# Both full attentions with stationary values, the division ahead of the turn, and dilated scores, bias and index products in another form

**Trace summary.** The page is one execution under the profiler, slowest core; times in us unless marked ns, Lnnn a source line. Parts: engine busy times, 40 slices in busy tenths (PEclk is TensorE's granted clock), DMA queues, the critical chain, the costliest instruction groups (busy, mean ns, idle before and its releaser), DMA issues.

```text
span 2462.2 us, 31117 instructions
## 1 busy us (share of the span) xinstructions
PE 2399.6 (97%) x11644; PEld 1914.1 (78%) x11644; DVE 984.3 (40%) x1627; ACT 971.2 (39%) x1611; POOL 913.0 (37%) x757
## 2 busy tenths in 40 slices
PE   7999999999998999999999999999999999999998
PEld 6776787555556898899987878888878887888887
DVE  3276545878884233354334631111221224211113
ACT  3343533656653343343444342221344444322223
POOL 4432241424442433313333135444432322455442
PEclk9999999999999999999999999999999999999999
DMA  5421146899982423312223123333232221333332
GB/s 175 167 66 55 35 133 245 332 387 390 380 336 103 140 71 101 105 50 69 87 90 101 35 69 95 95 102 92 86 115 85 69 69 35 103 97 92 102 90 90
DMA packets 210220, 316.17 MB, mean 128 GB/s; under 512 B 20624, under 2 KB 140176, under 8 KB 200256
## 3 DMA queue, kind: packets, MB, share of 16 engines
q1 hardware_dynamic: 202368, 301.89, 35.9%
q0 software_dynamic: 7744, 12.76, 1.6%
HBM read 300.81 MB, written 22.71 MB: 131 GB/s over the span
## 4 chain that ended last, share of the span: by engine, by line
PE 85%; issue 4%; DVE 3%; DMA 3%; ACT 2%; POOL 2%; SPq 0%; DVEq 0%; ACTq 0%; POOLq 0%
PE bank L872 21%; PE bank L874 20%; PE bank L873 20%; PE bank L1313 4%; DMA w_ring<-in_w_gate 2%; PE bank L1470 2%; POOL w_low L3032 2%; PE bank L1492 2%; PE bank L1125 2%; PE bank L1297 2%; PE bank L1292 2%; PE bank L911 2%; PE bank L1104 1%; PE bank L1115 1%; PE bank L1479 1%
## 5 line engine op out<-in xcount | busy, mean ns | idle before, releaser
L3032 POOL TENSOR_TENSOR w_low<-raw,w_high 128x512 fp32r<-128x512 f32 x568 | 748.7, 1350 | 1221.2 <-ACT w_high L1730 1189.3
L872 PE MATMUL bank<-h_high,w_high 128*128 128x512 f32 x1088 | 432.2, 397 | 2.3 <-DVE h_low L2297 2.3
L874 PE MATMUL bank<-h_high,w_low 128*128 128x512 f32 x1088 | 424.2, 390 | 0.0
L873 PE MATMUL bank<-h_low,w_high 128*128 128x512 f32 x1088 | 423.7, 389 | 0.0
L1730 ACT ACTIVATE w_high<-raw 128x2048 fp32r<-128x2048 f32 x145 | 277.0, 1910 | 291.4 <-PE bank L874 278.4
L872 PE MATMUL bank<-w_high,h_high 128*128 128x512 f32 (+2 forms) x832 | 331.3, 398 | 10.7 <-ACT qk L2065 4.7
L874 PE MATMUL bank<-w_high,h_low 128*128 128x512 f32 (+2 forms) x832 | 312.5, 376 | 0.0
L873 PE MATMUL bank<-w_low,h_high 128*128 128x512 f32 (+2 forms) x832 | 312.4, 375 | 0.0
L872 PEld LDWEIGHTS bank<-h_high,w_high 128*128 128x128 f32 x1088 | 204.3, 188 | 51.3 <-DVE h_low L2297 6.1
L874 PEld LDWEIGHTS bank<-h_high,w_low 128*128 128x128 f32 x1088 | 204.2, 188 | 43.3
L873 PEld LDWEIGHTS bank<-h_low,w_high 128*128 128x128 f32 x1088 | 204.5, 188 | 39.8
(11 more groups left out here) (374 smaller groups left out, 3430.9 us busy)
## 6 DMA issues: line engine op xcount, KB each, us to landing
raw<-in_ffn_w_gu SPq DMA_DIRECT2D x88, 512.0 KB, 4.6
raw<-in_a_w_in SPq DMA_DIRECT2D x72, 512.0 KB, 4.7
w_ring<-in_w_gate SPq DMA_DIRECT2D x35, 1024.0 KB
w_ring<-in_w_up SPq DMA_DIRECT2D x35, 1024.0 KB
w_ring<-in_w_down SPq DMA_DIRECT2D x35, 1024.0 KB, 7.7
raw<-in_ffn_w_down SPq DMA_DIRECT2D x40, 512.0 KB, 4.6
raw<-in_w_in SPq DMA_DIRECT2D x34, 512.0 KB, 4.6
raw<-in_b_w_in SPq DMA_DIRECT2D x24, 512.0 KB, 4.9
```

The source lines that it names most:

```text
L872: pe.matmul(out, sta[0], mov[0], start=start, stop=False)
L873: pe.matmul(out, sta[0], mov[1], start=False, stop=False)
L874: return pe.matmul(out, sta[1], mov[0], start=False, stop=stop)
L3032: last = pool.tensor_tensor(out=w_low[:, slot, cols], in0=raw[:, slot, cols], in1=w_high[:, slot, cols].bitcast(F32), op=ALU.subtract)
```

**Old kernel.**

| | before |
|---|---|
| median of 3 runs | 2469.59 us (2465.23 to 2470.81) |
| the profiled execution | 2463.99 us |
| its span | 2462.2 us |
| PE busy | 2399.6 us (97%) |
| PE weight loads (PEld) busy | 1914.1 us (78%) |
| VectorE (DVE) busy | 984.3 us (40%) |
| ScalarE (ACT) busy | 971.2 us (39%) |
| granted TensorE clock | 0.995 of 2.4 GHz, mean |
| PE's share of the chain that ended last | 85% |

**Task.**

```python
# block one: 8 heads of 64, the keys picked by an index score, T5 bias by distance
rel = relu(einsum('bqhd,bsd->bqhs', qi, k_idx))          # index scores
index = einsum('bqhs,bqh->bqs', rel, wi)                 # the largest are picked
bias = rel_bias[t5_bucket(dist)]
p = softmax(where(valid, scores + bias, -inf), axis=-1)
o = einsum('bqhk,bqkr->bqhr', p, c_sel)
# block two, layer one: three dilated patterns, 16 heads of 64
p = exp(s - m); den = sum(p)
o = einsum('bcnhij,bcnjhd->bcnihd', p / den, vb)
# block two, layer two ("fox"): 16 heads of 64, causal, with decay
s = einsum('bihd,bjhd->bhij', qi, k) * scale + ci[..., None] - ck[:, :, None, :]
p = softmax(where(causal, s, NEG_INF), axis=-1)
o = einsum('bhij,bjhd->bihd', p, vf)
```

**Change tried.** In both full attentions the values become the stationary operand (128 by 64), and the turned probabilities (128 columns) move. Two heads write the two halves of the output's partitions, alternating instruction pairs, so the output comes out already turned. The division moves: each unit's probabilities are multiplied by the reciprocal of their row sum, on VectorE, ahead of their turn. The transposes of the attention's output are gone; its split into high and low reads the product's bank or a VectorE copy of it. A pair's value products now come at the start of the next pair, and VectorE takes both score units of a pair before it divides either. In the dilated attention two units' scores are issued alternately, one on each half of the contraction rows. The bias rows become F32R products over 128 rows (high and low parts stacked, the rest zero). The low index product reads all 128 rows. Left out below: declarations, the renaming of the routing's semaphores, the second load of the buckets, loops that call `pair` for `unit`.

```diff
                 pe.wait_ge(band_copied, 2 * h)
             else:
-                pe.wait_ge(band_vec_loaded, 32)
                 pe.wait_ge(relb_wide_done, 1)
-            pe.matmul(SB[0][:, 0:T], relb_wide[:, h, :], onehot[:, 0:T], start=True, stop=True)
-            pe.matmul(SB[1][:, 0:P], relb_wide[:, h, :], onehot[:, T:BAND], start=True, stop=True)\
+            pe.matmul(SB[0][:, 0:T], relb_wide[:, h, :], onehot_r[:, 0:T], start=True, stop=True)
+            pe.matmul(SB[1][:, 0:P], relb_wide[:, h, :], onehot_r[:, T:BAND], start=True, stop=True)\
               .then_inc(band_psum, 1)
 
 
@@ -1034,7 +1032,7 @@
             out, cols, k = SB[unit % 2], slice(qt * P, (qt + 1) * P), (qt + 1) * P
 
             pe.matmul(out[:, 0:k], q_[:, cols], ki_high[:, 0:k], start=True, stop=False)
-            pe.matmul(out[:, 0:k], q_[rows, cols], ki_low[rows, 0:k], start=False, stop=True).then_inc(ix_scores, 1)
+            pe.matmul(out[:, 0:k], q_[:, cols], ki_low[:, 0:k], start=False, stop=True).then_inc(ix_scores, 1)
 
         unit = 0
         for i in range(4):
...
@@ -1117,24 +1115,26 @@
                 last.then_inc(at_turned, 1)
 
             def times_values(u):
+
                 qt, h = divmod(u, heads)
-                pe.wait_ge(at_copied, base + u + 1)
-                if h == 0 and qt >= 2:
+                pe.wait_ge(at_copied, base + u + 2)
+                if h == 0 and tile0 + qt >= 2:
                     pe.wait_ge(at_done, tile0 + qt - 1)
                 for kt in range(qt + 1):
-                    last = pe.matmul(G[qt % 2][:, h * DH:(h + 1) * DH], pt_[:, u % deep, kt * P:(kt + 1) * P],
-                                     v_[:, kt, h * DH:(h + 1) * DH], start=(kt == 0), stop=(kt == qt))
-                if h == heads - 1:
+                    for i in range(2):
+                        last = pe.matmul(G[qt % 2][DH * i:DH * i + DH, h // 2 * P:(h // 2 + 1) * P],
+                                         v_[:, kt, (h + i) * DH:(h + i + 1) * DH], pt_[:, i, kt * P:(kt + 1) * P],
+                                         start=(kt == 0), stop=(kt == qt))
+                if h == heads - 2:
                     last.then_inc(at_out, 1)
 
             def pair(u):
+                if u:
+                    times_values(u - 2)
                 turn_probs(u)
-                if u >= 1:
-                    times_values(u - 1)
                 turn_probs(u + 1)
                 if u + deep < units:
                     scores(u + deep)
-                times_values(u)
 
             scores(0)
             for u in range(0, units, 2):
...
                     mov = (u_high[:, k, :], u_low[:, k, :]) if b % 2 == 0 else (h_high[:, k, :], h_low[:, k, :])
                     last = pass3(G[PJ_BANK[b][m]][:, :], (wh[:, k, cc], wl[:, k, cc]), mov, k == 0, k == 3)
                 last.then_inc(pj_out, 1)
-                if b == 0 and m < 2:
-
-                    pe.wait_ge(at_done, NT)
-                    pe.wait_ge(at_copied, 32)
-                    for c in (2 * m, 2 * m + 1):
-                        turn([o_tok[:, t, c * P:(c + 1) * P] for t in range(NT)])
         phase_mark()
         phase_mark()
 
...
             units = NT * per_tile
 
             def scores(u):
-                t, q = divmod(u, per_tile)
+
                 if u >= 2:
-                    pe.wait_ge(at_read, unit0 - 32 + u - 1)
-                for e in range(hu):
-                    h = first_head(q, hu) + 2 * e
-                    rows = slice(DH * (h % 2), DH * (h % 2) + DH)
-                    q_ = dqT[rows, h // 2, t * P:(t + 1) * P]
-                    keys = ([t, t - 1] if t else [0, 0]) if g == 0 else [t]
-                    for z, kt in enumerate(keys):
-                        o = (e * len(keys) + z) * P
-                        last = pe.matmul(SB[u % 2][:, o:o + P], q_, dkT[rows, h // 2, kt * P:(kt + 1) * P],
-                                         start=True, stop=True)
-                last.then_inc(at_scores, 1)
+                    pe.wait_ge(at_read, unit0 - 32 + u)
+                for i in range(4):
+                    for w in (u, u + 1):
+                        t, q = divmod(w, per_tile)
+                        keys = ([t, t - 1] if t else [0, 0]) if g == 0 else [t]
+                        e, z = divmod(i, len(keys))
+                        h = first_head(q, hu) + 2 * e
+                        rows = slice(DH * (h % 2), DH * (h % 2) + DH)
+                        last = pe.matmul(SB[w % 2][:, i * P:(i + 1) * P], dqT[rows, h // 2, t * P:(t + 1) * P],
+                                         dkT[rows, h // 2, keys[z] * P:(keys[z] + 1) * P], start=True, stop=True)
+                        if i == 3:
+                            last.then_inc(at_scores, 1)
 
             def turn_probs(u):
                 pe.wait_ge(at_prob, unit0 + u + 1)
@@ -1494,12 +1489,14 @@
                 if q == per_tile - 1:
                     last.then_inc(at_out, 1)
 
-            def unit(u):
+            def pair(u):
                 turn_probs(u)
+                turn_probs(u + 1)
                 if u + 2 < units:
                     scores(u + 2)
                 if u >= 1:
                     times_values(u - 1)
+                times_values(u)
 
             if v < 5:
                 project(v + 1, 0)
...
             else:
                 steps = [lambda g=g, i=i: out_fox(g, i) for g in range(16) for i in range(out_group(g)[3])]
-            rest = attend(96 + 16 * r, 28 + NT * r, fqT[r % 2], fkT[r % 2], fV[r % 2], fsc, fPT, diagonal,
+            rest = attend(96 + 16 * r, 32 + 16 * r, 28 + NT * r, fqT[r % 2], fkT[r % 2], fV[r % 2], fsc, fPT, diagonal,
                           steps, FOX_STEPS if r < 3 else OUT_STEPS, QUAD, chunk[0])
             for step in rest[:len(rest) // 2] if r == 3 else rest:
                 step()
             pe.wait_ge(at_done, 28 + NT * (r + 1))
             pe.wait_ge(at_copied, 96 + 16 * (r + 1))
-            for m in range(2):
-                turn([fo_tok[:, t, m * P:(m + 1) * P] for t in range(NT)])
         for step in rest[len(rest) // 2:]:
...
         for i in range(2, 8):
             empty_fox(0, i)
             fox_blocks(0, i)
+        def fox_high(r, t):
+
+            act.wait_ge(at_out, 28 + NT * r + t + 1)
+            act.activation(o_high[:, 2 * r:2 * r + 2, t * P:(t + 1) * P],
+                           G[t % 2][:, 0:2 * P].rearrange("p (m q) -> p m q", m=2), ACT.Copy).then_inc(at_high, 1)
+
...
         mul(ws_t[:, :, :], src[:, :].rearrange("p (g i) -> p g i", g=4),
             cst[:, C_TRI:C_TRI + P].unsqueeze(1).broadcast_to([P, 4, P])).then_inc(turn_free, 1)
-        dve.wait_ge(band_vec_loaded, 32)
-        dve.tensor_copy(relb_wide[:, :, :], relb[:, :].unsqueeze(2).broadcast_to([32, HH, P]))\
-           .then_inc(relb_wide_done, 1)
+        dve.wait_ge(band_vec_loaded, 48)
+        bias_rows = relb[:, :].unsqueeze(2).broadcast_to([32, HH, P])
+        step(dve.tensor_copy(relb_wide[0:32, :, :], bias_rows))
+        sub(relb_wide[32:64, :, :], bias_rows, relb_wide[0:32, :, :].bitcast(F32))
+        dve.tensor_copy(onehot_r[0:64, :], onehot[:, :]).then_inc(relb_wide_done, 1)
         dve.wait_ge(act_step, 1)
         step(dve.reciprocal(rstd[:, :], rms[:, :]))
...
 
                 dve.tensor_tensor_reduce(sc_[:, u % 3, 0:k], S3[u % deep][:, 0:k], bias(t, h, k), 1.0, -TAKEN,
                                          ALU.add, ALU.min, nmx[:, u:u + 1]).then_inc(at_max, 1)
-                if h == 1 and t:
-                    tile_end(t - 1)
-
-            for u in range(NT * heads):
-                unit(u)
+
+            def normal(u):
+
+                k = (u // heads + 1) * P
+                dve.wait_ge(at_prob, base + u + 1)
+                step(dve.reciprocal(rinv[:, u:u + 1], rsum[:, u:u + 1]))
+                dve.tensor_scalar(sc_[:, u % 3, 0:k], sc_[:, u % 3, 0:k], rinv[:, u:u + 1], None, ALU.mult)\
+                   .then_inc(at_norm, 1)
+
+            def beside(u):
                 for i in groups[u] if groups else ():
                     between(i)
+
+            for u in range(0, NT * heads, 2):
+                unit(u)
+                unit(u + 1)
+                beside(u)
+                normal(u)
+                normal(u + 1)
+                if u and u % heads == 0:
+                    tile_end(u // heads - 1)
+                beside(u + 1)
             tile_end(NT - 1)
-            for i in groups[NT * heads] if groups else ():
-                between(i)
+            beside(NT * heads)
 
         dve.wait_ge(toep_loaded, 16 * HH)
         def beside(i):
...
                 dve.wait_ge(gm_high, g + 1)
                 sub(u_low[:, g, :], uT[:, g, :], u_high[:, g, :].bitcast(F32)).then_inc(g_done, 1)
 
-        attend(0, 0, sc, lambda t, h, k: toep[:, h, T - k:T], o_tok, PICKS, beside)
+        def tile_out(t):
+
+            dve.wait_ge(at_out, t + 1)
```

(99 more changed lines are left out.)

23 lines of the change are left out of this document (11 added, 12 removed).

**Estimate beforehand.** TensorE, through the pace of its narrow instructions, was taken to bound the kernel. Savings of 53 us on its path, less new waits of 6 to 8 and 1 to 3 us, gave about 44 us: 2426 us, range 2400 to 2456.

**Outcome.** The edit saved 1.6% of the run time.

The changed kernel takes 2429.81 us (median of 4 runs, 2427.72 to 2433.85), beside 2469.72 us before (2465.23 to 2470.81). The ratio is 0.9844, with a 95% interval of 0.9826 to 0.9861, so the change gains about 40 us. Their spans differ by 30.5 us, so sizes are taken from medians and places from the traces.

A forecast was written before the change was run, and what follows sets the result against it.

The forecast's parts named there:

- The dilated scores: Dilated attention: scores alternating between two halves fall from 137 to 95 ns on 512 records, about 21 us gained.
- The bias rows: Bias products: the wide half takes 9.0 us and should lose some 6 us as F32R.
- The low index product: Index products on TensorE: the change saves about 2 us.
- The value products and the output turns: Full attentions: 480 value records fall from 136 to about 95 ns, about 19 us; output transposes go, about 5 us.
- The division's waits: VectorE's divisions ahead of the turns: 6 to 8 us of new TensorE waits in the first attention, 1 to 3 us elsewhere.
- Beside the fox attention VectorE has room: Fox attention: VectorE has room for the divisions; only 1 to 3 us of new waits at turns outside the first attention.
- The other side: Full attentions: output halves don't overlap, value products gain nothing, division waits pass the remaining gain: 2480 us; slower had chance 0.05.

**Why the prediction came out near, with misses that cancelled.**

Predicted were 2426 us in a range of 2400 to 2456 us; measured were 2429.8 us, a gain of 39.9 us where 44 had been summed. That the total is so near is luck. The main cause of the gain is what stands beside the full attentions: with the full attentions left as they were and only the dilated scores, bias rows and low index product changed, the kernel took 2429.5 us. With only the full attentions changed it took 2470.7 us against 2468.4 us, a ratio of 1.0009 (0.9999 to 1.0018). The sum came out near because two misses cancelled: about 10 us too little for the other parts, about 15 us too much for the full attentions.

**The dilated scores, 21 us forecast, 23.3 us measured.** The mechanism was right: instructions that alternate between the two halves of the contraction rows overlap. The pace was mis-sized at 95 ns a record. In most groups it went from 135 to 68 ns between starts, a full halving, which is about 30 us over the stage (from 66.3 to 36.5 us, the time between these groups' starts and those of the next, summed over the dilated stretch). Some was lost again, as TensorE now waits 5.4 us in total for ScalarE's probabilities (2.7 us before) and 3.4 us for a low part at the last pattern's start, and a longer stretch at the lower clock follows there (below). With only the dilated attention changed, the four runs lay between 2438.6 and 2448.7 us, so the 23.3 us are known to some 4 us.

**The bias rows, 6 us forecast, about 6.7 us by difference.** The kernel with dilated scores, bias rows and index product changed beat the one with the dilated part alone by 15.7 us, of which the index product alone gives 9.0 us. This difference is as uncertain as the 23.3 us. By place the traces show somewhat less: from the first to the last bias product 50.6 us before and 43.5 us after, but the first comes 2.7 us later and TensorE waits 1.7 us for the prepared rows, so 4.4 us arrive.

**The low index product, 2 us forecast, 9.0 us measured.** This step failed. I costed a 64-row product among 128-row ones by the duration of its own record, 498 against 389 ns. The starts of its neighbours come late too, 0.39 us for each of 24. With that product alone changed to read all 128 rows the kernel took 2459.1 us against 2468.1 us.

**The value products and the output turns, 24 us forecast, 16.7 us measured.** With the division left out, the changed kernel took 2412.8 us, 16.7 us less than the kernel with the full attentions as they were (2429.5 us). The over-estimate comes in part from reading 136 ns a record as the pace of before (busy time by count). Every short group's busy time ends in a tail under the next group. Between starts those products took 104 ns before and 71 ns after in the fox attention (33.3 and 22.7 us for 320), so 33 ns a record were won and not the forecast 41, from 136 to 95. Output halves do overlap, as forecast, but where a unit has only one key tile there is nothing to win: two groups of 2 records before took 0.17 to 0.19 us each, one group of 4 takes 0.37 us. And of the 10.6 us that the fox attention's products won only some 3.5 us arrived in its stretch (211.5 us with the full attentions as they were, 208.0 us with the division left out). One loss is seen: at each round's end the last pair's value products wait for the copy of its turned probabilities, 3.8 us in total.

**The division's waits, 7 to 11 us forecast, 17.0 us measured.** With the division left out of both full attentions, so that their outputs are not divided, the changed kernel took 17.0 us less. This term was mis-sized most, and with it the net of the full attentions: 13 to 17 us forecast, nothing measured. The place was right. The first attention lost 13.1 us of it (93.0 us with the division, 79.9 us without), in the stretch where VectorE also picks keys. VectorE's own work grew by 16.9 us there, near the 14 forecast; what failed is how little of it was to reach TensorE. It is a matter of VectorE's work, at least in part: with the division it is busy 90 to 94% of the first three query tiles, 65.4 us, which is more than the 59.9 us that they take without. With the picks moved behind the divisions, the same work in another order, the kernel took 2431.7 us, no less than the changed kernel. "Beside the fox attention VectorE has room" was wrong in effect: VectorE was busy 88 of 212 us there and TensorE still lost 4.3 us, because a share of busy time does not say how long one division takes when a turn waits for it. The stall that recurs in the first three rounds, in the changed kernel's order of time:

```profile
1964.32 5.22 POOL L3057 TENSOR_TENSOR w_low<-raw,w_high 128x512 fp32r<-128x512 f32 x4 [10.09 <-ACT w_high L1722]
...
1965.07 0.77 DVE L2477 TENSOR_SCALAR fsc<-fsc,rinv 128x384 f32<-128x384 f32 x1
...
1965.94 1.23 DVE L2477 TENSOR_SCALAR fsc<-fsc,rinv 128x384 f32<-128x384 f32 x1
```

and the wait behind it, on TensorE:

```profile
1967.23 0.55 PE L1113 MATMUL bank<-cst,fsc 128*128 128x128 f32 x3 [0.79 <-DVE fsc L2477]
```

The two divisions take 0.77 and 1.23 us while GpSimd splits weights beside them; the same form takes 0.42 us whenever GpSimd is idle. That pair of units lasts 6.03 us against 4.93 us before and 4.87 us with the division left out, in three rounds alike, and in the fourth round one pair takes 7.03 instead of 6.06 us. These four stalls, 4.4 us, are the fox attention's whole loss to the division. The later pairs of a round gain only 0.34 us each, so one such stall eats three pairs' gain.

**The other side.** It was to come from output halves that do not overlap, ending at 2480 us. They overlap, so that condition never came. The cost of the division alone took the full attentions' gain away, but not more.

**What to carry to other kernels.**

Read a narrow instruction's pace between starts, in the order of time: busy time by count overstates short groups, and a record's own duration hides what a lone instruction of another tile shape costs its neighbours. Products on the two halves of the array are worth issuing alternately in long runs, and here reading all 128 rows, filled or zero, was cheaper than a lone product on 64. Before work moves from behind a product into the chain ahead of it (here a division for each unit in place of one for each tile), time that chain with its instructions as long as they are when the neighbours are busy; a light engine is no proof of a short wait. And read the engine's share by tile and not over the stage, since 85% of a stage was 94% of one of its tiles.

**What was unexpected on the chip.**

**VectorE's division and GpSimd.** In the changed kernel the multiplication by the reciprocal took 0.29, 0.35, 0.42 and 0.49 us for 128, 256, 384 and 512 columns in all 66 cases without GpSimd beside it, and 0.43 to 1.32 us in the 30 cases beside it. The maximum over a bank and one SBUF tile took 0.56 us for 384 columns either way. The Trainium skill, "SBUF — State Buffer", in the section "SBUF: two separate sides", says that GpSimd and VectorE share one pair of ports, that the one that starts first holds it for its whole instruction, and that this concerns VectorE's instructions with two SBUF inputs or in a two-port mode. By that rule, the trace agrees: the maximum, with one SBUF input and one from the bank, is not slowed, and the multiplication, which is, takes 0.067 us for each further 128 columns where the maximum takes 0.13 us. The 30 cases took 19.1 us more than such instructions take alone, 3.7 us of it in the first attention and 15.4 us in the fox attention. No run here moved GpSimd's work away, so the share of this in the 17.0 us stays open.

**The granted clock after gaps.** At the last pattern of the dilated attention the changed kernel's TensorE is granted half its clock, the 1.2 GHz level, for some 14 us (stretches of 4 us; columns: stretch and its length, busy time of PE, PEld, DVE, ACT and POOL, granted clock, DMA share and GB/s):

```profile
1304.00:1308.00 4.00, 2.41 (x14) 1.60 (x12) 0.00 (x0) 2.64 (x7) 0.00 (x0) 1.00 0.77 260
1308.00:1312.00 4.00, 1.43 (x9) 1.25 (x10) 2.14 (x4) 2.28 (x3) 2.62 (x3) 0.92 0.01 3
1312.00:1316.00 4.00, 2.66 (x15) 1.93 (x15) 1.84 (x4) 2.54 (x7) 2.33 (x2) 0.50 0.20 19
1316.00:1320.00 4.00, 4.00 (x27) 3.78 (x25) 2.53 (x7) 0.88 (x3) 0.00 (x0) 0.50 0.70 247
1320.00:1324.00 4.00, 4.00 (x13) 3.32 (x13) 0.00 (x0) 0.81 (x4) 0.00 (x0) 0.50 0.00 0
```

TensorE had been busy 3.8 of 8 us ahead of it, and what it waited for just before the fall was the low part of the next turned columns:

```profile
1310.57 1.54 PE L1415 MATMUL bank<-cst,xn 128*128 128x128 f32 x8 [3.38 <-DVE h_low L2285]
```

The kernel before has one stretch of 3.4 us at the lower level in this part, and the kernel with the dilated part alone has the long one too (0.50 over 16 us). With the picks moved behind the divisions, which changes nothing in the dilated attention, the low stretch lasted 6.8 us and the dilated attention took 520.9 instead of 524.0 us. So pairing gives a little of its gain back through the clock; that one comparison puts 3.1 us on 6.9 us at the lower level.
